# Moving the key transposes of a chunked RWKV-7 scan, and their copy, to other places in the issue order

**Trace summary.** One profiled execution on the slowest core, in us unless ns is written; L12 is line 12 of the kernel. 1 busy time (PEld: TensorE's weight loads), 2 busy tenths in 40 slices (PEclk: granted clock), 3 DMA queues, 4 the chain that ended last, 5 costly groups with the idle time before them and its releaser, 6 DMA issues. The chain is left out here.

```text
span 1085.3 us, 31987 instructions
## 1 busy us (share of the span) xinstructions
PE 1005.1 (93%) x14375; PEld 907.3 (84%) x14375; DVE 641.6 (59%) x952; ACT 426.4 (39%) x708; POOL 409.3 (38%) x372
## 2 busy tenths in 40 slices
PE   5699999999999999994699999999999998899997
PEld 3399999999989888983699999999999997566685
DVE  5351059776457302245688888888888885546532
ACT  5361102100124332222355655666555665434311
POOL 8111112311205312322446555566676665512200
PEclk9699999999999999996699999999999999999999
DMA  9711422111122110000000000000000004421331
GB/s 356 268 37 62 178 84 79 40 39 39 39 83 81 42 39 1 1 1 11 1 4 4 4 4 4 4 4 5 4 4 4 4 4 159 135 109 35 121 117 59
DMA packets 30564, 61.46 MB, mean 57 GB/s; under 512 B 3368, under 2 KB 21972, under 8 KB 29276
## 3 DMA queue, kind: packets, MB, share of 16 engines
q1 hardware_dynamic: 30428, 59.42, 15.5%
HBM read 49.68 MB, written 9.73 MB: 55 GB/s over the span
## 5 line engine op out<-in xcount | busy, mean ns | idle before, releaser
L681 PE MATMUL ps<-input_rounded,weights_rounded 128*128 128x386 f32 x768 | 264.0, 344 | 4.1 <-DVE input_rest L788 2.8
L683 PE MATMUL ps<-input_rounded,weights_rest 128*128 128x386 f32 x768 | 260.7, 339 | 0.0
L682 PE MATMUL ps<-input_rest,weights_rounded 128*128 128x386 f32 x768 | 260.4, 339 | 0.0
L1464 POOL TENSOR_TENSOR arena<-arena,lvl 128x512 f32<-128x512 f32 x108 | 138.8, 1300 | 78.2 <-ACT arena L1372 46.4
L470 POOL TENSOR_TENSOR weights_rest<-arena,weights_rounded 128x2048 fp32r<-128x2048 f32 x16 | 75.8, 4737 | 211.2 <-ACT weights_rounded L515 211.2
L681 PEld LDWEIGHTS ps<-input_rounded,weights_rounded 128*128 128x128 f32 x768 | 145.1, 189 | 10.9 <-issue 7.5
L682 PEld LDWEIGHTS ps<-input_rest,weights_rounded 128*128 128x128 f32 x768 | 145.3, 189 | 0.5
L683 PEld LDWEIGHTS ps<-input_rounded,weights_rest 128*128 128x128 f32 x768 | 145.4, 189 | 0.0
L1157 PE MATMUL ps<-arena 64*64 64x64 f32 x2880 | 107.0, 225 | 18.1 <-issue 14.6
L1157 PEld LDWEIGHTS ps<-arena 64*64 64x64 f32 x2880 | 95.2, 138 | 23.8 <-issue 17.1
L1167 PE MATMUL ps<-arena 64*64 64x64 f32 x2880 | 104.9, 223 | 5.4 <-DVE arena L1595 4.1
(11 more groups left out here) (247 smaller groups left out, 1700.8 us busy)
## 6 DMA issues: line engine op xcount, KB each, us to landing
arena<-in_w_in SPq DMA_DIRECT2D x16, 1024.0 KB, 5.2
arena<-in_ada_w SPq DMA_DIRECT2D x7, 1024.0 KB, 5.3
mix_scratch<-zc SPq DMA_DIRECT2D x4, 1158.0 KB, 9.7
out<-arena SPq DMA_DIRECT2D x9, 512.0 KB, 2.6
zc<-in_x_sample SPq DMA_DIRECT2D x4, 1024.0 KB, 9.1
hT<-in_ada_w SPq DMA_DIRECT2D x4, 1024.0 KB, 12.1
zc<-in_w_out SPq DMA_DIRECT2D x4, 1024.0 KB, 8.6
arena<-in_x_sample SPq DMA_DIRECT2D x8, 512.0 KB, 3.7
```

Source lines behind the costliest of these rows:

```text
L681: pe.matmul(o, w_hi[:, k, cut], hi_of_h[:, k, cols_b], start=(k == 0), stop=False)
L682: pe.matmul(o, w_hi[:, k, cut], lo_of_h[k][:, cols_b], start=False, stop=False)
L683: last = pe.matmul(o, w_lo[:, k, cut], hi_of_h[:, k, cols_b], start=False, stop=(k == KT - 1))
L1464: pool.tensor_tensor(Um[l % 3], UT, lvl[:, l, :].unsqueeze(1).to_broadcast([P, 2 * PAIRS, C]), ALU.mult).then_inc(q_um[l], 1)
```

**Timings so far.**

| what | value |
|---|---|
| median of three runs | 1085.96 us |
| profiled execution, its own time | 1087.09 us |
| span in the profile | 1085.3 us |
| TensorE busy | 1005.1 us, 93% of the span |
| VectorE, ScalarE, GpSimd busy | 641.6, 426.4, 409.3 us |
| from 560 to 891 us, busy of 331 us | TensorE 320.17, VectorE 278.74, ScalarE 195.59, GpSimd 202.59 us |
| granted TensorE clock there | 1.00 |
| key transposes (L1147), matmuls | 288, median 222 ns each |

**Task.**

```python
def step(s, inp):
    r_t, w_t, k_t, v_t, kk_t, a_t = inp
    sa = jnp.einsum('bhvk,bhk->bhv', s, kk_t)
    s = (s * w_t[:, :, None, :] - sa[..., None] * (kk_t * a_t)[:, :, None, :]
         + v_t[..., None] * k_t[:, :, None, :])
    return s, jnp.einsum('bhvk,bhk->bhv', s, r_t)
```

**Modification.** TensorE issues the key transposes of a chunk behind the update and right-hand side of the chunk ahead, just before that chunk's level-1 product, in place of before the level-4 product of the chunk ahead. They write PSUM banks 4 and 5, which the LoRA products use too, so a wait for the sums that read those banks (q_x) is added, and the wait for the copied keys (q_kv) moves from the LoRA products to the first gram. ScalarE's copy of the transposed keys moves from the end of its step to the next step, between copy_y of level 1 and the decay exponential. No arithmetic is changed.

```diff
                 def lora(n):
-                    earlier(pe, q_kv, 2 * n)
+                    earlier(pe, q_m[0], 2 * n)
...
                     if d == 0:
                         pe.wait_ge(q_x, 4 * (n + 1))
+                        earlier(pe, q_kv, 2 * n)
...
                 def transpose_keys(n):
                     pe.wait_ge(q_m[0], 2 * (n + 1))
+                    pe.wait_ge(q_x, 4 * min(n + 2, N))
...
                     if 0 <= n1 < N:
                         gram(n1, 1)
-                        transpose_keys(n1)
...
                         update(n2, 5)
                         rhs_end(n2)
                     if 0 <= n1 < N:
+                        transpose_keys(n1)
                         product(n1, 1)
...
                     if 0 <= n2 < N:
                         copy_y(n2, 1)
+                        keys_by_token(n2)
                     if n2 == N - 1:
                         round_w_out(1)
                     if 0 <= n1 < N:
                         decay(n1)
...
                         act.activation(S[0], by_channel(5), ACT.Copy).then_inc(q_fc, 1)
-                    if 0 <= n1 < N:
-                        keys_by_token(n1)
```

**Outcome.** Change in run time: +2.2%.

The changed kernel takes 1109.85 us, the median of four runs from 1107.09 to 1112.34 us, against 1086.11 us for the kernel before. The ratio is 1.022 with a 95% interval from 1.0208 to 1.0232: slower by 23.7 us.

The account below looks back on a forecast made before the run. In the scan, TensorE was taken as nearly full, with ScalarE close to the path at the queries. Earlier steps 0.8 + 0.6 - 0.5 = 0.9 us, later about 0.8; 17 x 0.85 = 14.5 onto 1085.96 made 1100.5 us, range 1090 to 1109.

Parts of the forecast that it names:

- the transposes' delay: Key transposes ahead of the level-1 product delay it 0.6 us; up to that much reaches the decay exponential in earlier steps.
- the time gained at their old place: Without the key transposes before it, the level-4 product starts about 0.5 us sooner after the level-3 product.
- the later steps: In later chunks the level-1 factor has slack over its product, so only the copies' 0.8 us a step holds.
- The copies ahead of the exponential cost 0.8 us a step: Key copies of 1.08 us on ScalarE, less 0.30 us slack, delay queries, transpose of X and level-3 product 0.8 us.
- a loop over GpSimd: In later chunks a loop through GpSimd binds, so the cleared place before the level-4 product gives little back; no size.
- strongest way to the other side: Queries may have more slack than read, so only 0.5 us gained before each level-4 product counts: 8.5 us less, 1077.5 us.
- 17 times 0.85 us: Over 17 scan steps with both a copy and an exponential, 0.85 us more each, 14.5 us in all.

**Why the kernel became slower, and by more than predicted.**

The change made the kernel 23.7 us slower, 1109.85 us against 1086.11. The main cause is one chain on which it put two delays of 0.96 us each: level-1 product on TensorE, its factor and the turning of the decays on VectorE, inverse decay, the copies and the exponential on ScalarE, the queries on VectorE, and behind them the transpose of X that the level-3 product on TensorE waits for. The exponential came 1.92 us later in a step (9.25 in place of 7.33 us after the step's right-hand side), 0.25 us of it went into slack at the queries, and the level-3 product came 1.65 us later. The numbers that show it: with only the copy moved behind the exponential the changed kernel took 1093.95 us, with only the transposes moved behind the level-1 product 1096.57 us, and the kernel before with nothing but two more copies ahead of its exponential 1097.67 us.

The prediction said 1100.5 us with a range of 1090 to 1109. The direction and the chain were right; the time lies above the range, because three terms of its sum had wrong sizes: the transposes' delay (0.6 us taken, 0.96 measured), the time gained at their old place (0.5 us taken, 0.15 left of it at the end of the step) and the later steps (0.8 us taken, 1.35 measured). Step by step:

- **The copies ahead of the exponential cost 0.8 us a step: right.** It was read from 1.08 us of copies and 0.30 us of slack. Two more copies in the kernel before made an earlier step 0.75 us longer and a later one 0.90 us. The Trainium skill, in "ScalarE: Activation LUTs", section "What ACT_TABLE_LOAD costs", gives an activation with immediate scale and bias 186 ns plus 0.833 ns for each element of a partition, and an overlap of about 93 ns between neighbours: as an estimate from that page 612 ns for 512 elements, and 1.13 us for two in a row. The trace agrees roughly, with 1.08 us for the pair.
- **The transposes ahead of the level-1 product push its factor, and behind it the exponential, by up to 0.6 us: mis-sized, it was 0.96 us.** The factor (I minus the product, on VectorE) started 4.41 us after the right-hand side, before 3.46, and the inverse decay on ScalarE 0.96 us later than before. The transposes themselves take 0.64 us (717.60 to 718.24). The other 0.31 us is an overlap that went away: before, the product's first matmul started 2.26 us after the step's right-hand side, among the last ones of the right-hand side, while the transposes start only at 2.57 us, when those are through. With the transposes put behind the product, the product started at 2.26 us again and the factor at 3.45.
- **Clearing the place ahead of the level-4 product gains 0.5 us a step: right for that product, wrong for the step.** From the level-3 to the level-4 product it took 4.38 us in place of 4.84. But the key transposes had hidden the time in which VectorE masks the result of the second gram. Without them the v transposes, next on TensorE, wait 0.35 us for that mask (17 waits, 7.3 us in all, against 2 waits and 0.8 us before), and the way from the level-4 to the level-5 product grew from 4.95 to 5.26 us. So 0.31 of 0.46 us was given back. The prediction stopped at the level-4 product and never looked at what the next group waits for. With 15 of the 16 key transposes left out of the kernel before, an earlier step became only 0.14 us shorter, a later one no shorter, and the kernel took 1083.53 us.
- **In later chunks only the copies count, 0.8 us a step: wrong, it was 1.35 us.** It relied on slack between the level-1 product and its factor, which was there, but less than the delay: VectorE's scan of the decays took 2.18 us there in place of 1.52, and the factor behind it started at 4.02 us. In the changed kernel it started at 4.50 us, 0.48 us later. The turning of the decays behind it took 1.00 us in place of 0.85, and the inverse decay came 0.65 us later. The prediction also said that a loop over GpSimd gives little of the gain back there; 0.13 us of 0.44 was left, and what took it was the same wait for VectorE's mask.

The sum of an earlier step, with measured terms: 1.92 us at the exponential, less 0.25 of slack, less 0.46, plus 0.31, makes 1.52 us, and the step grew from 22.19 to 23.70. That of a later step: 0.65 and 0.96 at the exponential, less 0.12 of slack, less 0.44, plus 0.31, makes 1.36 us, and the step grew from 22.45 to 23.80. In the profiles nine earlier steps were together 14.1 us longer, seven later ones 10.2 us, and the last of the 17 steps was 1.1 us shorter: 23.2 us. The prediction's 17 times 0.85 us made 14.5.

The two moves cost more together than one by one: the transposes' move alone costs 0.56 us in an earlier step (22.75 with the copies out of the way) and the copies alone 0.75, 1.31 in sum, while the change costs 1.51. Alone, each of them uses the 0.25 us of slack at the queries; together they use it only once. The prediction's strongest way to the other side, 1077.5 us, asked for enough slack at the queries to swallow the delays; the slack was those 0.25 us, so it did not happen.

The two profiled executions differ by 20.0 us and not by 23.7. The stretch of right-hand sides accounts for 22.7 us more; before it the changed kernel was 2.4 us ahead (548.6 against 551.0), and behind it, to the end, it was 0.3 us quicker. The other 3.7 us of the medians are the distance of the two profiled executions from their medians, 1.0 and 2.8 us. Over the four executions of the changed kernel, 1107.09, 1109.23, 1110.47 and 1112.34 us, TensorE's mean granted clock was 0.973, 0.971, 0.970 and 0.966: the longer the execution, the lower the clock. In which stretch the longer ones lost it was not profiled and stays open.

**What to carry to other kernels.**

When work is moved out of a place, follow the next few groups of that engine, not only the first: what the moved work was hiding becomes the next wait. When work is moved into a place, ask which engine takes the result next and whether it has slack, even if the moving engine looks free there; ScalarE was busy for 39% of the span here, and 1.04 us in front of one exponential cost 0.75 us in an earlier step. And when two moves land on one chain, their slack counts once.

**What the runs showed of the hardware.**

On TensorE, small matmuls of two groups run into each other, and a group between them can end that. In the kernel before, the timeline gives, for the last part of the right-hand side (L1196) and the level-1 product (L1157):

```profile
642.04 0.27 PE L1157 MATMUL ps<-arena 64*64 64x64 f32 x2
642.08 0.28 PE L1196 MATMUL ps<-arena 64*64 64x64 f32 x3
...
642.20 0.22 PE L1157 MATMUL ps<-arena 64*64 64x64 f32 x1
642.21 0.22 PE L1196 MATMUL ps<-arena 64*64 64x64 f32 x1
642.21 0.98 PE L1157 MATMUL ps<-arena 64*64 64x64 f32 x27
```

The program issues all of L1196 ahead of L1157, yet two matmuls of L1157 start at 642.04 and one of L1196 still starts at 642.21. By the program's operands, L1157 works on the two 64x64 quarters of the array on its diagonal and L1196 on the two others. With the transposes in between (717.60), each of which uses 64 rows and all 128 columns, no such mixing is seen. The Trainium skill, in "TensorE: Matmul & The Clock Gate", section "The mechanism" of its part on packing small matmuls, says that parts of the array can each hold weights of their own and compute outputs of their own, so that their work overlaps. The trace agrees: the matmuls that start at 642.04 and at 642.08 take 0.2 us or more each. The same section says that matmuls start and end strictly in program order, and there the trace differs: the start times above are not in that order, and the measurement decides.

The clock of TensorE while the scan fills also differed. In the stretch from 515 to 550 us the view of stretches gives (busy time and count of each engine, granted clock, DMA share, GB/s), first for the kernel before, then for the changed one:

```profile
515.00:550.00 35.00, 26.37 (x478) 24.59 (x475) 22.40 (x33) 13.73 (x28) 15.03 (x16) 0.70 0.01 2
```

```profile
515.00:550.00 35.00, 27.10 (x542) 25.09 (x542) 22.45 (x39) 13.41 (x28) 17.56 (x18) 0.77 0.01 2
```

From 530 to 535 us the granted clock was 0.50 in the kernel before and 0.96 in the changed one, the lower of the clock's two levels, 1.2 GHz, and nearly all the time the higher, 2.4 GHz. A level update took 1.97 us in the first (at 534.41) and 1.15 us in the second (at 532.17). Just ahead of the stretch, TensorE had waited 9.22 us for VectorE in both kernels, at a granted clock of 0.50 from 500 to 515 us.

Over all six traces the granted clock from 515 to 550 us and the start of the first right-hand side go together: 0.70 and 551.0 us in the kernel before, 0.71 and 550.1 with 15 of 16 transposes left out, 0.73 and 549.0 with two more copies, 0.77 and 548.6 in the changed kernel, 0.78 and 547.8 with its copies behind the rate, 0.82 and 546.6 with its transposes behind the level-1 product. The three traces with the transposes moved have the higher clocks, but the kernel with two more copies came within 0.4 us of the changed one with TensorE's order as it was. What part the order has in the 2.4 us by which the changed kernel was ahead stays open.
